# Gate and up products of the feed-forwards with tokens stationary and two weight blocks streamed together, on one Trainium2 core

## The chip, the core and the metric

The kernel runs on one core of a Trainium2 chip. The metric is the device time of one execution in microseconds. TensorE (PE) multiplies, VectorE (DVE) and ScalarE (ACT) do the elementwise work, SyncE (SP) issues the weight loads. All data is float32.

## What is computed

The reference runs two blocks on 256 tokens of width 1024. The first is a mixing layer with a mixture of 64 experts. The second has two layers, each with two feed-forwards (four in all, width 2816) around a mixer. The change touches the feed-forwards alone:

```python
def swiglu(x, w_gate, w_up, w_down):
    return (jax.nn.silu(x @ w_gate) * (x @ w_up)) @ w_down

x = layer_norm(alpha * x + 0.5 * swiglu(x, ffn_w_gate[l, 0], ffn_w_up[l, 0], ffn_w_down[l, 0]), ln_g[l, 0], ln_b[l, 0])
...
x = layer_norm(alpha * x + 0.5 * swiglu(x, ffn_w_gate[l, 1], ffn_w_up[l, 1], ffn_w_down[l, 1]), ln_g[l, 2], ln_b[l, 2])
```

## The kernel before

The order of the stages is fixed in the code: the first block (`Front`, `Experts`), then `ffn(0)`, `conv`, `ffn(1)`, `ffn(2)`, `lstm`, `ffn(3)`. Every engine has its own instruction list, and semaphores with fixed counts tie the lists together.

A feed-forward goes over its 2816 features in 11 chunks (`NFC`) of 256. SP loads the gate and the up weights of a chunk, 1 MB each, into two neighbouring slots of a ring of eight (`load`, L1189, `ffn`, L1196); a slot is free again when PE has counted it in `spent`.

Gate and up are not multiplied block by block. The 1024 inputs, the 256 features and the 256 tokens are each halved, and seven products of half-size blocks take the place of eight (a Winograd scheme). DVE makes the sums of weight blocks that this needs (`weight_sums`, L1748, four operations of 512 columns for each 1 MB of weights, into one of five slots of `N.sums`), and the sums of tokens once for each feed-forward (`token_sums`, L1775). On PE, `product(c, p)` (L1246) does product `p` of chunk `c`, for gate (`which` 0) and up (`which` 1), in four steps over the inputs. Its weight block of 128 x 128 is the stationary operand and the 128 tokens are streamed, so its result has features on the partitions and tokens in the columns. A chunk is `plain(c)` (L1265: products 1 and 2, which need no sums) and `mixed(c)` (L1273: products 3, 5, 7, 6 and 4). Even chunks use PSUM banks 4 to 7, odd ones banks 0 to 3; the upper half of the bank of product 1 stays unused.

Behind PE, `keep` on ACT (L1554) copies product 1 to SBUF. `post` on DVE (L1788, seven operations of 256 columns) puts the products together into `N.cb`, ACT takes `Silu` of the gate half (L1565), and `hidden` on DVE (L1812) multiplies it with the up half into `N.hT`, which has features on the partitions, as the down product needs it. `hidden_sums` (L1816) makes the sums for down.

`down(c, p)` (L1278) has seven products too, each of one matmul with 512 columns of down weights streamed, summed over the chunks in PSUM banks 0 to 6. At the start of a feed-forward PE turns the normalised rows (`turn`, L1229), runs `plain(0)`, `turn` of the second half, and `plain(1)`, and waits for the token sums before `mixed(0)`.

The other stages use PE with other shapes, among them `group` (L1328, weights stationary, 256 tokens streamed), `token_group` (L1448, tokens stationary, 256 weight columns streamed), `turn_p` (L1344, sixteen transposes of 128 x 128) and `turn_o` (L1361, four).

Of the kernel before, what the change touches and what calls it, by code (L numbers as in the profile page):

```python
# [12 lines left out]
P = 128  # L13
# [1120 lines left out]
def sum_slot(n, x):  # L1134
    return (SUM_AT[n] + x) % SUMS


def sum_before(n, x):
    order = [(m, y) for m in range(4) for y in range(FPOS)]
    for m, y in reversed(order[:order.index((n, x))]):  # L1140
        if sum_slot(m, y) == sum_slot(n, x):
            return m, y


def whole(K, M, E, N, X, Y, out):

    nc, ps, sem, dram, h = K.nc, K.ps, K.sem, K.dram, K.h
    names = ("spent", "used", "sum", "post", "hsum", "tx", "lone", "kept", "act", "hid", "bank", "mv", "root", "zn", "turned", "xt_v", "xt_a", "rows", "sumsq", "stored",
# [3 lines left out]
    cs = {n: sem("c_" + n) for n in ("qx", "gate", "pad", "b", "xs_mm", "xmax", "xp", "xt_mm", "xt_out", "xo_mm", "xo_out",  # L1152
                                     "xy_mm", "xy_out")}
    ls = {n: sem("l_" + n) for n in ("qx", "gates", "na", "lf", "em_in", "em", "row", "pad", "conv", "silu", "va", "og", "xs_mm",
                                     "xmax", "xp", "xt_mm", "xt_out", "xo_mm", "xo_out", "xy_mm", "xy_out", "bc_mm", "col_mm",
# [29 lines left out]
    with nc.Block() as block:  # L1185
# [42 lines left out]
        def _(pe):  # L1228
# [107 lines left out]
            def scores(a, layer):  # L1336
                pe.wait_ge(a["qx"], 2)
                for n in range(TT * XH):
                    t, hh = divmod(n, XH)
                    mm = pe.matmul(ps[:, 4 + n // 2, (n % 2) * NM:(n % 2 + 1) * NM], X.qx[:, hh, t * P:(t + 1) * P],  # L1340
                                   K.memk[:, layer, hh, :], start=True, stop=True)
                mm.then_inc(a["xs_mm"], 1)

            def turn_p(a):  # L1344
                pe.wait_ge(a["xp"], TT * XH)
# [4 lines left out]
                i.then_inc(a["xt_mm"], 1)  # L1350

            def attend(a, layer):
                pe.wait_ge(a["xt_out"], 1)
# [5 lines left out]
                mm.then_inc(a["xo_mm"], 1)  # L1359

            def turn_o(a):  # L1361
                pe.wait_ge(a["xo_out"], 1)
# [3 lines left out]
                i.then_inc(a["xy_mm"], 1)  # L1366
# [17 lines left out]
            def conv():  # L1384
# [6 lines left out]
                scores(cs, 0)  # L1391
                group(at + 3, 3)
                group(at + 4, 0)
                turn_p(cs)
# [4 lines left out]
                attend(cs, 0)  # L1399
                pe.wait_ge(cs["gate"], 2)  # L1400
                group(at + 7, 3)
                turn_o(cs)
# [5 lines left out]
                def tail(n):  # L1408
                    if n == 0:
                        pe.wait_ge(cs["xy_out"], 1)  # L1410
# [4 lines left out]
            def lstm():  # L1415
# [11 lines left out]
                scores(ls, 1)  # L1427
# [3 lines left out]
                turn_p(ls)  # L1431
# [4 lines left out]
                attend(ls, 1)  # L1436
# [22 lines left out]
                turn_o(ls)  # L1459
# [7 lines left out]
                pe.wait_ge(ls["xy_out"], 1)  # L1467
# [51 lines left out]
        def _(a):  # L1519
# [28 lines left out]
            def ffn(n, j, first=False):  # L1548
# [26 lines left out]
            def exps(q):  # L1575
                a.wait_ge(q["xmax"], 1)
                for n in range(TT * XH):
                    a.activation(X.xp[:, n, :], ps[:, 4 + n // 2, (n % 2) * NM:(n % 2 + 1) * NM], ACT.Exp, bias=X.xmx[:, n:n + 1],
                                 scale=SC, accum_out=X.xsum[:, n:n + 1]).then_inc(q["xp"], 1)

            def p_out(q):
                a.wait_ge(q["xt_mm"], 1)
                a.activation(X.xpT[:, :, :, :].rearrange("p n m t -> p (n m t)"), ps[:, 4:8, :].rearrange("p b n -> p (b n)"),
                             ACT.Copy).then_inc(q["xt_out"], 1)

            def conv():
# [6 lines left out]
                exps(cs)  # L1593
                gate(1)
                p_out(cs)
# [4 lines left out]
            def lstm():  # L1600
# [6 lines left out]
                exps(ls)  # L1607
                p_out(ls)
# [36 lines left out]
        def _(v):  # L1645
# [139 lines left out]
            def ffn(n, j):  # L1785
# [62 lines left out]
            def queries(q, bank, at):  # L1848
                v.wait_ge(s["spent"], at + 1)
                src = ps[:, bank, :].rearrange("p (j t) -> p j t", j=2)  # L1850
                v.tensor_copy(X.qx[:, 0::2, :], src[0:64, :, :]).then_inc(q["qx"], 1)
                v.tensor_copy(X.qx[:, 1::2, :], src[64:128, :, :]).then_inc(q["qx"], 1)

            def highest(q):
                v.wait_ge(q["xs_mm"], 1)
                c(v.tensor_reduce(X.xmx[:, :], ps[:, 4:8, :].rearrange("p b (n m) -> p (b n) m", n=2), AX.X, ALU.max))
                v.tensor_scalar(X.xmx[:, :], X.xmx[:, :], -SC, None, ALU.mult).then_inc(q["xmax"], 1)

            def attended(q):
                v.wait_ge(q["xp"], TT * XH)  # L1860
                c(v.reciprocal(X.xsum[:, :], X.xsum[:, :]))
                v.wait_ge(q["xo_mm"], 1)
                v.tensor_tensor(X.xo[:, :, :].rearrange("p t (h e) -> p (t h) e", h=XH),
                                ps[:, 4, :].rearrange("p (n e) -> p n e", e=XD), mid(X.xsum[:, :], XD), ALU.mult).then_inc(q["xo_out"], 1)

            def turned_out(q):
                v.wait_ge(q["xy_mm"], 1)
                v.tensor_copy(X.mixT[:, 6:8, :], ps[:, 5, :].rearrange("p (m t) -> p m t", m=2)).then_inc(q["xy_out"], 1)

            def conv():  # L1870
# [3 lines left out]
                queries(cs, 0, at)  # L1874
# [19 lines left out]
                highest(cs)  # L1894
                product(1)
                product(2)
                attended(cs)
                gated(0)
                turned_out(cs)
# [6 lines left out]
            def lstm():  # L1906
                at = AT_LSTM
                rows(4)
                queries(ls, 1, at)
# [43 lines left out]
                highest(ls)  # L1953
# [5 lines left out]
                attended(ls)  # L1959
# [3 lines left out]
                turned_out(ls)  # L1963
# [217 lines left out]
```

## Time and profile before

| what | value |
|---|---|
| median of 3 runs | 2258.3 us (2258.16 to 2258.77) |
| the profiled execution: its own time / its span | 2258.04 us / 2256.0 us |
| PE busy | 1840.8 us, 82% |
| DVE busy | 859.8 us, 38% |
| ACT busy | 213.9 us, 9% |
| PE on L1257 (gate and up), sum of its four groups | 583.1 us, 4928 instructions |
| PE on L1284 (down), sum of its four groups | 293.6 us, 616 instructions |

The busy time of a group counts the overlap of its pipelined instructions once, so the mean duration of one instruction is longer than the time that it adds; the latter is read from the distance between starts. A line number is a line of the kernel before. "Granted clock" or PEclk is TensorE's clock as a share of its full 2.4 GHz.

### The profile page before, as it was taken

Reading aid. Unit: us, or ns where it says so; the run is one execution under the profiler, and the core shown is the slowest. Engines: PE = TensorE matmul, PEld = TensorE weight load, DVE = VectorE, ACT = ScalarE, POOL = GpSimd, SP = SyncE. Lnnn points to the kernel's source line nnn. Section 1 sums busy time; section 2 is a strip of 40 time slices with the busy share of each in tenths; the row PEclk is TensorE's granted clock in tenths of the full one; section 3 lists DMA queues with packets and bytes.
Section 4 is the critical chain, followed back from the end, with each engine's and each line's share of the span. In section 5 each row is a group of like instructions: output and inputs, shape, how many; then the busy total and the mean of one; then the engine's idle time right before and its main releaser. Section 6 shows DMA issues by size and latency. Waiting matters only on the chain.

```text
span 2256.0 us, 26121 instructions
## 1 busy us (share of the span) xinstructions
PE 1840.8 (82%) x11348; PEld 1220.6 (54%) x11348; DVE 859.8 (38%) x1804; ACT 213.9 (9%) x407; POOL 17.9 (1%) x41
## 2 busy tenths in 40 slices
PE   8997556666656666565699999999999999989997
PEld 6764222222222222122299658699579946858973
DVE  2223111110111111110276742476776766347675
ACT  2320000000000000000110011000010002201000
POOL 1100000000000000000000000000000000000000
PEclk9998788888888887778899999999999999999999
DMA  9257999999999999999955543365545544315550
GB/s 277 96 227 289 427 428 427 428 428 427 428 426 428 428 427 428 428 428 428 376 179 167 190 150 130 113 205 177 179 148 170 187 149 149 112 56 187 178 187 27
DMA packets 183338, 604.62 MB, mean 268 GB/s; under 512 B 17773, under 2 KB 135975, under 8 KB 159159
## 3 DMA queue, kind: packets, MB, share of 16 engines
q1 hardware_dynamic: 177600, 595.51, 68.2%
q10 hardware_dynamic: 5623, 7.42, 1.0%
q8 instruction: 91, 1.49, 0.3%
q14 instruction: 24, 0.20, 0.0%
HBM read 601.86 MB, written 1.05 MB: 267 GB/s over the span
## 4 chain that ended last, share of the span: by engine, by line
PE 63%; DMA 30%; DVE 3%; SPq 3%; issue 1%; ACT 1%; ACTq 0%; DVEq 0%
PE banks L1257 24%; PE banks L1284 11%; DMA e_W<-in_expert_w_up 10%; DMA e_W<-in_expert_w_down 10%; DMA e_W<-in_expert_w_gate 9%; PE banks L889 6%; PE banks L1332 5%; PE banks L897 3%; PE banks L1376 3%; PE banks L1452 2%; PE banks L198 2%; SPq L143 1%; SPq L869 1%; DMA x_ring<-in_ffn_w_up 1%; PE banks L393 1%
## 5 line engine op out<-in xcount | busy, mean ns | idle before, releaser
L889 PE MATMUL banks<-e_W,e_xT 128*32 128x512 f32 x2048 | 288.8, 727 | 191.1 <-DMA e_W<-in_expert_w_up 103.4
L889 PEld LDWEIGHTS banks<-e_W,e_xT 128*32 128x32 f32 x2048 | 79.9, 131 | 387.8 <-issue 386.5
L897 PE MATMUL banks<-e_W,e_hT 128*32 128x512 f32 x960 | 136.8, 734 | 135.2 <-DMA e_W<-in_expert_w_down 135.2
L1257 PE MATMUL banks<-x_xs,x_sums 128*128 128x128 f32 x2112 | 243.0, 275 | 0.0
L1257 PEld LDWEIGHTS banks<-x_xs,x_sums 128*128 128x128 f32 x2112 | 239.4, 192 | 0.0
L1257 PE MATMUL banks<-x_xT,x_ring 128*128 128x128 f32 x1408 | 168.1, 279 | 8.5 <-DVE x_xT L1672 6.8
L1257 PEld LDWEIGHTS banks<-x_xT,x_ring 128*128 128x128 f32 x1408 | 164.0, 195 | 9.5 <-DVE x_xT L1672 7.5
L897 PEld LDWEIGHTS banks<-e_W,e_hT 128*32 128x32 f32 x960 | 37.9, 132 | 223.3 <-issue 223.3
L1059 DVE TENSOR_TENSOR c_h<-c_h,banks 128x1024 f32<-128x1024 f32 x32 | 39.1, 1221 | 305.2 <-PE banks L917 305.2
L1284 PE MATMUL banks<-x_sums,x_hs 128*128 128x512 f32 x264 | 125.0, 592 | 0.0
L1332 PE MATMUL banks<-x_xT,x_ring 128*128 128x256 f32 x544 | 121.6, 385 | 1.6 <-DVE x_xT L1672 1.6
L1055 DVE TENSOR_TENSOR e_xT<-banks,e_fng 128x512 f32<-128x512 f32 x32 | 20.6, 685 | 250.1 <-PE banks L877 250.1
L1332 PEld LDWEIGHTS banks<-x_xT,x_ring 128*128 128x128 f32 x544 | 104.4, 193 | 17.4 <-DVE x_xT L1672 2.0
L1083 DVE TENSOR_TENSOR e_hid<-e_act,banks 128x512 f32<-128x512 f32 x16 | 11.0, 688 | 247.5 <-PE banks L889 247.5
L1257 PE MATMUL banks<-x_xT,x_sums 128*128 128x128 f32 x704 | 86.2, 276 | 2.6 <-DVE x_xs L1783 2.6
L1257 PE MATMUL banks<-x_xs,x_ring 128*128 128x128 f32 x704 | 85.8, 275 | 0.0
L1284 PEld LDWEIGHTS banks<-x_sums,x_hs 128*128 128x128 f32 x264 | 50.2, 190 | 63.1 <-issue 63.1
L1257 PEld LDWEIGHTS banks<-x_xT,x_sums 128*128 128x128 f32 x704 | 82.1, 192 | 3.4 <-DVE x_xs L1783 3.4
L1257 PEld LDWEIGHTS banks<-x_xs,x_ring 128*128 128x128 f32 x704 | 82.1, 192 | 0.0
L1284 PE MATMUL banks<-x_ring,x_hT 128*128 128x512 f32 x176 | 81.4, 592 | 0.0
L1801 DVE TENSOR_TENSOR x_us<-x_p,banks 128x256 f32<-128x256 f32 x44 | 18.5, 420 | 156.4 <-PE banks L1257 156.4
L917 PE MATMUL banks<-e_y,e_mixT 128*128 128x512 f32 x128 | 61.3, 622 | 18.3 <-ACT e_y L1024 17.1
(455 smaller groups left out, 2017.8 us busy)
## 6 DMA issues: line engine op xcount, KB each, us to landing
e_W<-in_expert_w_gate SPq DMA_DIRECT2D x64, 2048.0 KB, 20.9
e_W<-in_expert_w_up SPq DMA_DIRECT2D x64, 2048.0 KB, 20.6
e_W<-in_expert_w_down SPq DMA_DIRECT2D x64, 2048.0 KB, 21.5
x_ring<-in_ffn_w_gate SPq DMA_DIRECT2D x44, 1024.0 KB, 5.5
x_ring<-in_ffn_w_up SPq DMA_DIRECT2D x44, 1024.0 KB, 7.7
x_ring<-in_ffn_w_down SPq DMA_DIRECT2D x44, 1024.0 KB, 5.0
x_ring<-in_w_in_mlstm SPq DMA_DIRECT2D x13, 1024.0 KB, 5.2
x_ring<-in_w_in_conv SPq DMA_DIRECT2D x10, 1024.0 KB, 5.1
```

The source lines that it names most:

```text
L143: sp.dma_start(dst, src).then_inc(ld["params"], 16)
L198: i = pe.matmul(o, lhs(k), rhs(k), start=(k == 0), stop=(k == KD - 1))
L393: pe.matmul(ps[:, 4 + 2 * t + n, :], M.yT[:, k, t * P:(t + 1) * P], K.wout[:, k, n * 512:(n + 1) * 512], start=(k == 0), stop=False)
L889: i = pe.matmul(ps[SLOT * j:SLOT * (j + 1), b, :], E.xT[:, x, k, SLOT * j:SLOT * (j + 1)], E.W[:, slot0 + j, k * DE:(k + 1) * DE], start=( ...
L897: i = pe.matmul(ps[SLOT * j:SLOT * (j + 1), 2 + c, :], E.hT[:, f, SLOT * j:SLOT * (j + 1)], E.W[:, slot0 + j, f * D + c * 512:f * D + (c + ...
L917: i = pe.matmul(ps[:, 6 - 2 * t + c, :], E.mixT[:, x, t, :], E.y[:, c * 512:(c + 1) * 512], start=True, stop=True)
L1059: return v.tensor_tensor(K.h[:, t, :], K.h[:, t, :], ps[:, 6 - 2 * t:8 - 2 * t, :].rearrange("p b n -> p (b n)"), ALU.add)
L1257: mm = pe.matmul(ps[:, bank, lo + which * P:lo + (which + 1) * P], a, b, start=(k == 0), stop=(k == 3))
L1284: mm = pe.matmul(ps[:, DB[p], :], a, b, start=(c == 0), stop=(c == NFC - 1))
L1332: mm = pe.matmul(ps[:, bank, f2 * S:(f2 + 1) * S], w8(i)[:, k, f2 * P:(f2 + 1) * P], N.xT[:, k, :], start=(k == 0), stop=(k == KD - 1))
L1376: mm = pe.matmul(yb(t, m), X.mixT[:, 2 * kk + k2, t * P:(t + 1) * P], w2(at + n)[:, k2, m * 512:(m + 1) * 512], start=(n == 0 and k2 == 0) ...
L1452: mm = pe.matmul(ps[:, bank, t * FC:(t + 1) * FC], N.xT[:, k, t * P:(t + 1) * P], w8(i)[:, k, :], start=(k == 0), stop=(k == KD - 1))
```

## The change

In gate and up, tokens become the stationary operand and weights the streamed one. Where the blocks of gate and up lie in neighbouring slots, one instruction streams both (256 columns in two runs of 128); where the pair crosses the end of the ring (8 slots, raw weights) or of `N.sums` (5 slots, sums), two instructions of 128 columns remain. The results have tokens on the partitions. `hidden` writes its product in place of `N.act`, PE transposes it in four blocks (`turn_hid`) into a free bank (`hid_bank`), and ACT copies it to `N.hT` (`hid_out`). `turn_hid(c - 2)` stands behind `mixed(c)`, and the last two stand in the down products. The semaphores of the memory attention in the two mixers become one set, `xs`, for both layers, with counts that go on; their order and places stay.

The core of the diff:

```diff
+def hid_bank(c):
+    return 7 if c >= NFC - 2 else 4 if c % 2 == 0 else 0
...
-                    for which in range(2):
-                        i = at + 2 * c + which
-                        w, m = w8(i), N.sums[:, sum_slot(n, 2 * c + which), :, :].rearrange("p j (k f) -> p j k f", k=4)
+                    i, raw = at + 2 * c, p in (1, 2, 4)
+                    places = (sum_slot(n, 2 * c), sum_slot(n, 2 * c + 1))
+                    one = (i + 1) % RING == i % RING + 1 if raw else places[1] == places[0] + 1
+                    for which in (None,) if one else range(2):
+                        ring = slice(i % RING, i % RING + 2) if one else slice((i + which) % RING, (i + which) % RING + 1)
+                        slots = slice(places[0], places[0] + 2) if one else slice(places[which], places[which] + 1)
+                        o = ps[:, bank, lo:lo + 2 * P] if one else ps[:, bank, lo + which * P:lo + (which + 1) * P]
+                        if raw:
+                            w = W[:, ring, :].rearrange("p s (k f) -> p s k f", k=KD)
+                        else:
+                            m = N.sums[:, slots, :, :].rearrange("p s j (k f) -> p s j k f", k=4)
                         for k in range(4):
-                            a, b = {1: (w[:, k, 0:P], N.xT[:, k, t0]), 2: (w[:, 4 + k, 0:P], N.xT[:, 4 + k, t0]),
-                                    3: (m[:, 3, k, :], N.xT[:, 4 + k, t1]), 4: (w[:, 4 + k, P:FC], N.xs[:, 3, k, :]),
-                                    5: (m[:, 0, k, :], N.xs[:, 0, k, :]), 6: (m[:, 1, k, :], N.xs[:, 1, k, :]),
-                                    7: (m[:, 2, k, :], N.xs[:, 2, k, :])}[p]
-                            mm = pe.matmul(ps[:, bank, lo + which * P:lo + (which + 1) * P], a, b, start=(k == 0), stop=(k == 3))
-                        if p == 1 and which:
-                            mm.then_inc(s["lone"], 1)
-                        if p == 6:
-                            mm.then_inc(s["used"], 1)
-                        if p == 4:
-                            mm.then_inc(s["spent"], 1)
+                            x = {1: N.xT[:, k, t0], 2: N.xT[:, 4 + k, t0], 3: N.xT[:, 4 + k, t1], 4: N.xs[:, 3, k, :], 5: N.xs[:, 0, k, :],
+                                 6: N.xs[:, 1, k, :], 7: N.xs[:, 2, k, :]}[p]
+                            if raw:
+                                b = w[:, :, k + 4 * (p != 1), P * (p == 4):P * (p == 4) + P]
+                            else:
+                                b = m[:, :, {3: 3, 5: 0, 6: 1, 7: 2}[p], k, :]
+                            mm = pe.matmul(o, x, b, start=(k == 0), stop=(k == 3))
+                    if p == 1:
+                        mm.then_inc(s["lone"], 1)
+                    if p == 6:
+                        mm.then_inc(s["used"], 2)
+                    if p == 4:
+                        mm.then_inc(s["spent"], 2)
+
+                def turn_hid(c):
+                    pe.wait_ge(s["hid"], NFC * n + c + 1)
+                    if c < NFC - 2:
+                        pe.wait_ge(s["kept"], (NFC + 1) * n + c + 3)
+                    if c == NFC - 1:
+                        pe.wait_ge(s["hidT"], NFC * n + c)
+                    for b in range(4):
+                        mm = pe.transpose(ps[:, hid_bank(c), b * P:(b + 1) * P], N.act[:, c % 2, b, :], K.ident[:, :])
+                    mm.then_inc(s["hid_mm"], 1)
 
                 def plain(c):
                     wait_chunk(pe, at + 2 * c)
                     wait_chunk(pe, at + 2 * c + 1)
                     if c >= 2:
                         pe.wait_ge(s["post"], NFC * n + c - 1)
+                    if c >= 4:
+                        pe.wait_ge(s["hidT"], NFC * n + c - 3)
                     product(c, 1)
                     product(c, 2)
...
                 for c in range(2, NFC):
                     plain(c)
                     mixed(c)
+                    turn_hid(c - 2)
                 pe.wait_ge(s["post"], NFC * n + NFC - 1)
+                pe.wait_ge(s["hidT"], NFC * n + NFC - 3)
                 for c in range(2):
...
                 pe.wait_ge(s["post"], NFC * n + NFC)
+                pe.wait_ge(s["hidT"], NFC * n + NFC - 2)
                 for c in range(2):
                     for p in (3, 7, 4):
                         down(c, p)
+                turn_hid(NFC - 2)
                 for c in range(2, NFC - TAIL):
                     wait_down(c)
                     for p in (1, 2, 6, 5, 3, 7, 4):
                         down(c, p)
+                    if c == 3:
+                        turn_hid(NFC - 1)
                 for c in range(NFC - TAIL, NFC):
                     wait_chunk(pe, at + 2 * NFC + c)
+                pe.wait_ge(s["hidT"], NFC * n + NFC)
...
+                def hid_out(c):
+                    a.wait_ge(s["hid_mm"], NFC * n + c + 1)
+                    a.activation(N.hT[:, c, :, :].rearrange("p b t -> p (b t)"), ps[:, hid_bank(c), :], ACT.Copy).then_inc(s["hidT"], 1)
+
                 keep(0)
                 keep(1)
                 for c in range(NFC):
+                    if c >= 2:
+                        hid_out(c - 2)
                     a.wait_ge(s["post"], NFC * n + c + 1)
-                    if c >= 2:
-                        a.wait_ge(s["hid"], NFC * n + c - 1)
                     a.activation(N.act[:, c % 2, :, :], N.cb[:, c % 2, :, 0, :], ACT.Silu).then_inc(s["act"], 1)
                     if c < NFC - 2:
                         keep(c + 2)
                     if c == 2:
                         load_rows(j + 1)
+                hid_out(NFC - 2)
+                hid_out(NFC - 1)
...
                 def hidden(cc):
                     v.wait_ge(s["act"], NFC * n + cc + 1)
-                    v.tensor_tensor(N.hT[:, cc, :, :], N.act[:, cc % 2, :, :], N.cb[:, cc % 2, :, 1, :], ALU.mult).then_inc(s["hid"], 1)
+                    v.tensor_tensor(N.act[:, cc % 2, :, :], N.act[:, cc % 2, :, :], N.cb[:, cc % 2, :, 1, :], ALU.mult).then_inc(s["hid"], 1)
 
                 def hidden_sums(cc):
-                    v.wait_ge(s["hid"], NFC * n + cc + 1)
+                    v.wait_ge(s["hidT"], NFC * n + cc + 1)
...
-            def scores(a, layer):
-                pe.wait_ge(a["qx"], 2)
+            def scores(layer):
+                pe.wait_ge(xs["qx"], 2 * (layer + 1))
...
```

## Rows read from the trace of the kernel before

**Rows 1.** The page: span, busy time of the engines, busy tenths in 40 slices

```profile
span 2256.0 us, 26121 instructions
PE 1840.8 (82%) x11348; PEld 1220.6 (54%) x11348; DVE 859.8 (38%) x1804; ACT 213.9 (9%) x407; POOL 17.9 (1%) x41
...
PE   8997556666656666565699999999999999989997
...
PEclk9998788888888887778899999999999999999999
```

**Rows 2.** Chain of waits, from 1150 us: start, us, what

```profile
1447.51 3.84 PE banks L1257 x32
...
1456.54 130.69 PE banks L1257 x1168
1587.24 63.53 PE banks L1284 x148
...
1656.64 5.47 PE banks L1257 x32
```

**Rows 3.** The page's costliest groups: the largest of L1257

```profile
L1257 PE MATMUL banks<-x_xs,x_sums 128*128 128x128 f32 x2112 | 243.0, 275 | 0.0
```

**Rows 4.** Windows, PE: stretch, busy (instructions), granted clock, DMA share, GB/s

```profile
1500.00:1550.00 50.00, 50.00 (x451) 1.00 0.59 190
...
1376.50:1378.30 1.80, 1.80 (x18) 1.00 0.45 36
...
1659.00:1661.00 2.00, 2.00 (x12) 0.50 1.10 349
```

**Rows 5.** Timeline, DVE, the first operation of post in chunks 3 and 10 of ffn(1)

```profile
1499.73 0.42 DVE L1801 TENSOR_TENSOR x_us<-x_p,banks 128x256 f32<-128x256 f32 x1 [4.44 <-PE banks L1257]
...
1587.27 0.42 DVE L1801 TENSOR_TENSOR x_us<-x_p,banks 128x256 f32<-128x256 f32 x1 [2.58 <-PE banks L1257]
```

**Rows 6.** Chain of waits: matmuls of 256 streamed columns, weights (L1332) and tokens (L1452) stationary

```profile
1378.44 13.81 PE banks L1332 x64
...
1949.62 13.82 PE banks L1452 x64
```

**Rows 7.** Timeline, PE: transposes in the conv stage, with what follows them

```profile
1376.53 1.91 PE L1348 MATMUL banks<-c_ident,x_xp 128*128 128x128 f32 x16
1378.28 2.97 PE L1332 MATMUL banks<-x_xT,x_ring 128*128 128x256 f32 x13
```

**Rows 8.** Timeline, PE, 70 to 75 us: matmuls that stream four runs of 128

```profile
71.97 1.88 PE L274 MATMUL banks<-w_wkvb,w_kvT 128*128 128x512 f32 x4
```

**Rows 9.** Timeline, DVE and ACT, behind the end of chunk 3 of ffn(1)

```profile
1501.72 0.41 DVE L1810 TENSOR_TENSOR x_cb<-x_us,banks 128x256 f32<-128x256 f32 x1
...
1507.12 0.68 DVE L1814 TENSOR_TENSOR x_hT<-x_act,x_cb 128x512 f32<-128x512 f32 x1
...
1501.51 0.39 ACT L1557 ACTIVATE x_p<-banks 128x256 f32<-128x256 f32 x1 [11.22 <-PE banks L1257]
...
1502.44 0.63 ACT L1565 ACTIVATE x_act<-x_cb 128x512 f32<-128x512 f32 x1 [0.54 <-DVE x_cb L1810]
```

**Rows 10.** Timeline, end of ffn(1): last DVE sum for the down product of chunk 2, that product, ACT's next copy

```profile
1595.98 0.29 DVE L1825 TENSOR_TENSOR x_hs<-x_hT,x_hs 128x128 f32<-128x128 f32 x1
...
1599.09 1.88 PE L1284 MATMUL banks<-x_ring,x_hT 128*128 128x512 f32 x4
...
1637.92 0.60 ACT L1571 ACTIVATE x_pd<-banks 128x512 f32<-128x512 f32 x1 [47.58 <-PE banks L1284]
```

**Rows 11.** Timeline, PE: the start of ffn(2) and of mixed(0)

```profile
1656.64 5.47 PE L1257 MATMUL banks<-x_xT,x_ring 128*128 128x128 f32 x32 [2.44 <-DVE x_xT L1672]
...
1662.82 3.74 PE L1257 MATMUL banks<-x_xT,x_ring 128*128 128x128 f32 x32
1667.30 2.05 PE L1257 MATMUL banks<-x_xT,x_sums 128*128 128x128 f32 x16 [0.75 <-DVE x_xs L1783]
```

More of the change, by code:

```diff
@@ L1147, in whole @@
     nc, ps, sem, dram, h = K.nc, K.ps, K.sem, K.dram, K.h
-    names = ("spent", "used", "sum", "post", "hsum", "tx", "lone", "kept", "act", "hid", "bank", "mv", "root", "zn", "turned", "xt_v", "xt_a", "rows", "sumsq", "stored",
+    names = ("spent", "used", "sum", "post", "hsum", "tx", "lone", "kept", "act", "hid", "hid_mm", "hidT", "bank", "mv", "root", "zn", "turned", "xt_v", "xt_a", "rows", "sumsq", "stored",
              "ld_lstm")
@@ L1151, in whole @@
     arrived = [sem(f"s_arrived{n}") for n in range(RING)]
[L1152 to L1155, printed above, removed]
+    xs = {n: sem("x_" + n) for n in ("qx", "xs_mm", "xmax", "xp", "xt_mm", "xt_out", "xo_mm", "xo_out", "xy_mm", "xy_out")}
+    cs = {n: sem("c_" + n) for n in ("gate", "pad", "b")}
+    ls = {n: sem("l_" + n) for n in ("gates", "na", "lf", "em_in", "em", "row", "pad", "conv", "silu", "va", "og", "bc_mm", "col_mm",
                                      "col", "wt", "masked", "sc_mm", "pt", "num_mm", "hv", "hroot", "ogg", "y", "y_mm", "y_out")}
@@ L1341, in scores, with turn_p @@
                                    K.memk[:, layer, hh, :], start=True, stop=True)
-                mm.then_inc(a["xs_mm"], 1)
-            def turn_p(a):
-                pe.wait_ge(a["xp"], TT * XH)
+                mm.then_inc(xs["xs_mm"], 1)
+            def turn_p(layer):
+                pe.wait_ge(xs["xp"], TT * XH * (layer + 1))
                 for n in range(TT * XH):
@@ L1349, in turn_p, with attend @@
                                          X.xp[:, n, m * P:(m + 1) * P], K.ident[:, :])
-                i.then_inc(a["xt_mm"], 1)
-            def attend(a, layer):
-                pe.wait_ge(a["xt_out"], 1)
+                i.then_inc(xs["xt_mm"], 1)
+            def attend(layer):
+                pe.wait_ge(xs["xt_out"], layer + 1)
                 for n in range(TT * XH):
@@ L1358, in attend, with turn_o @@
                                        start=(m == 0), stop=(m == 1))
-                mm.then_inc(a["xo_mm"], 1)
-            def turn_o(a):
-                pe.wait_ge(a["xo_out"], 1)
+                mm.then_inc(xs["xo_mm"], 1)
+            def turn_o(layer):
+                pe.wait_ge(xs["xo_out"], layer + 1)
                 for m in range(2):
@@ L1390, in conv @@
                 group(at + 2, 2)
-                scores(cs, 0)
+                scores(0)
                 group(at + 3, 3)
                 group(at + 4, 0)
-                turn_p(cs)
+                turn_p(0)
                 pe.wait_ge(cs["gate"], 1)
@@ L1398, in conv @@
                 group(at + 6, 2)
-                attend(cs, 0)
+                attend(0)
                 pe.wait_ge(cs["gate"], 2)
                 group(at + 7, 3)
-                turn_o(cs)
+                turn_o(0)
                 pe.wait_ge(cs["pad"], 2)
@@ L1430, in lstm @@
                 group(at + 4, 1)
-                turn_p(ls)
+                turn_p(1)
                 pe.wait_ge(ls["pad"], 1)
@@ L1573, in ffn, with exps, p_out @@
                 norm(j + 1)
-            def exps(q):
-                a.wait_ge(q["xmax"], 1)
+            def exps(layer):
+                a.wait_ge(xs["xmax"], layer + 1)
                 for n in range(TT * XH):
                     a.activation(X.xp[:, n, :], ps[:, 4 + n // 2, (n % 2) * NM:(n % 2 + 1) * NM], ACT.Exp, bias=X.xmx[:, n:n + 1],
-                                 scale=SC, accum_out=X.xsum[:, n:n + 1]).then_inc(q["xp"], 1)
-            def p_out(q):
-                a.wait_ge(q["xt_mm"], 1)
+                                 scale=SC, accum_out=X.xsum[:, n:n + 1]).then_inc(xs["xp"], 1)
+            def p_out(layer):
+                a.wait_ge(xs["xt_mm"], layer + 1)
                 a.activation(X.xpT[:, :, :, :].rearrange("p n m t -> p (n m t)"), ps[:, 4:8, :].rearrange("p b n -> p (b n)"),
-                             ACT.Copy).then_inc(q["xt_out"], 1)
+                             ACT.Copy).then_inc(xs["xt_out"], 1)
             def conv():
@@ L1592, in conv @@
                 gate(0)
-                exps(cs)
+                exps(0)
                 gate(1)
-                p_out(cs)
+                p_out(0)
                 gate(2)
@@ L1606, in lstm @@
                 a.activation(X.em[:, :], X.em[:, :], ACT.Exp, scale=-1.0).then_inc(ls["em"], 1)
-                exps(ls)
-                p_out(ls)
+                exps(1)
+                p_out(1)
                 for g in range(6):
@@ L1846, in ffn, with queries, highest, attended @@
                 merged(n, j + 1, 0.5 / ALPHA, at + FPOS)
-            def queries(q, bank, at):
+            def queries(layer, bank, at):
                 v.wait_ge(s["spent"], at + 1)
                 src = ps[:, bank, :].rearrange("p (j t) -> p j t", j=2)
[L1851 to L1855, printed above, removed]
+                v.tensor_copy(X.qx[:, 0::2, :], src[0:64, :, :]).then_inc(xs["qx"], 1)
+                v.tensor_copy(X.qx[:, 1::2, :], src[64:128, :, :]).then_inc(xs["qx"], 1)
+            def highest(layer):
+                v.wait_ge(xs["xs_mm"], layer + 1)
                 c(v.tensor_reduce(X.xmx[:, :], ps[:, 4:8, :].rearrange("p b (n m) -> p (b n) m", n=2), AX.X, ALU.max))
-                v.tensor_scalar(X.xmx[:, :], X.xmx[:, :], -SC, None, ALU.mult).then_inc(q["xmax"], 1)
-            def attended(q):
-                v.wait_ge(q["xp"], TT * XH)
+                v.tensor_scalar(X.xmx[:, :], X.xmx[:, :], -SC, None, ALU.mult).then_inc(xs["xmax"], 1)
+            def attended(layer):
+                v.wait_ge(xs["xp"], TT * XH * (layer + 1))
                 c(v.reciprocal(X.xsum[:, :], X.xsum[:, :]))
-                v.wait_ge(q["xo_mm"], 1)
+                v.wait_ge(xs["xo_mm"], layer + 1)
                 v.tensor_tensor(X.xo[:, :, :].rearrange("p t (h e) -> p (t h) e", h=XH),
[L1864 to L1868, printed above, removed]
+                                ps[:, 4, :].rearrange("p (n e) -> p n e", e=XD), mid(X.xsum[:, :], XD), ALU.mult).then_inc(xs["xo_out"], 1)
+            def turned_out(layer):
+                v.wait_ge(xs["xy_mm"], layer + 1)
+                v.tensor_copy(X.mixT[:, 6:8, :], ps[:, 5, :].rearrange("p (m t) -> p m t", m=2)).then_inc(xs["xy_out"], 1)
             def conv():
@@ L1893, in conv @@
                 product(0)
-                highest(cs)
+                highest(0)
                 product(1)
                 product(2)
-                attended(cs)
+                attended(0)
                 gated(0)
-                turned_out(cs)
+                turned_out(0)
                 gated(1)
@@ L1962, in lstm @@
                 values(0)
-                turned_out(ls)
+                turned_out(1)
                 values(1)
```

20 lines of the change are left out of this document (10 added, 10 removed).

## The prediction

> **What bounds the kernel now.** The page comes first, for which engine is full and where [rows 1]. PE is busy 82% of the span; in the 40 slices it is at 9 tenths in most of the second half (slices 20 to 39, where all four feed-forwards lie), at a granted clock of 9 tenths or more. The first half runs at 5 to 6 tenths and belongs to the experts, which the change leaves alone. Next comes the chain of waits, for who sets the end there [rows 2]. In ffn(1) it is PE for 130.69 us at L1257 and then 63.53 us at L1284 without another name between: PE never waits once `mixed(0)` has begun. The page's group says the same for the largest form: no idle time before 2112 instructions [rows 3]. The windows show the clock at 1.00 there, thus 2.4 GHz, and PE busy for all of 50 us [rows 4]. So each instruction that PE gains or loses in a feed-forward goes into the time one for one, and work on DVE or ACT counts only where it makes PE wait.
>
> A duration can't be used for PE: an instruction is recorded as 275 ns long but they overlap [rows 3]. I use the distance between starts. `post` starts as a chunk of gate and up ends; from chunk 3 to chunk 10 of ffn(1) it moves from 1499.73 to 1587.27 [rows 5], 12.506 us for each chunk. A chunk is 7 products x 2 weights x 4 steps = 56 matmuls, each two instructions for float32 (4928 of them in 44 chunks), so 112 instructions: **111.66 ns each with 128 columns**.
>
> **Removed and added on PE.**
>
> 1. The merged matmuls. The trace has two sorts of 256 streamed columns with no wait inside: 64 in 13.81 us with weights stationary and 64 in 13.82 us with tokens stationary [rows 6]; the second is the changed product's own arrangement. That is **215.8 ns**, against 2 x 111.66 = 223.3 ns for the two it replaces: 7.5 ns saved for each merged instruction.
> The streamed operand is new in one way: two runs of 128, a ring slot apart. Bounds: if that costs all that the merging saves, 0; if it went at half of a 512-column instruction (63.53 us / 148 / 2 = 214.6 ns) [rows 2], 8.7 ns. The nearest row has four runs of 128 in 512 columns: four overlapping instructions span 1.88 us [rows 8]; less the 0.59 us that the last of them lasts, three distances make 1.29 us, 430 ns each, the same as the 429.3 ns of contiguous ones. So the runs cost nothing, and I take 7.5 ns.
> How many are merged: raw blocks (products 1, 2, 4) lie in the ring at AT_FFN + 2c, and AT_FFN is 0, 47, 80, 130. Only ffn(1) has odd places, and there chunks 0, 4 and 8 cross the end: 41 of 44 chunks merge, with 3 x 4 x 2 = 24 instructions each, 984. Sums (products 3, 5, 6, 7) lie at SUM_AT + 2c modulo 5; the pair crosses where that is 4, at two chunks of each feed-forward: 36 of 44 merge, with 32 each, 1152. Together **2136 merged instructions**; the other 656 stay at 128 columns and 111.66 ns.
> Of these, the 16 of `plain(1)` in each feed-forward lie in the gap in which PE waits for the token sums (0.75 us idle before `mixed(0)`) [rows 11] and gain nothing, and the 16 of `plain(0)` gain little where the clock is low. That leaves about 2056 x 7.5 ns = **15.5 us gained**.
>
> 2. The transposes. `turn_hid` is four transposes of 128 x 128 in each of 44 chunks, one instruction each: 176. The sixteen of `turn_p` start at 1376.53 and the matmul behind them at 1378.28 [rows 7]: 1.75 us, **109.4 ns each**, and the matmuls behind go on at their pace (13.81 us for 64) [rows 6], so changing over costs nothing. 176 x 109.4 ns = **19.3 us lost**. All of it lies in the full part of PE's list. Bounds: 107.3 ns (a quarter of the 429.3 of 512 columns) and the 272 ns that one lasts alone (below).
> The Trainium skill (TensorE: Matmul & The Clock Gate, Part 4: PE-mode transpose) gives about 275 ns for a transpose in one kernel's context. A single record here agrees; by 275 ns for each the sum would lose 48 us instead of 19. The same section says that transposes don't count as activity for the clock. In this trace the clock stays at 1.00 through 1.8 us of them [rows 4], and `turn_hid` lasts a quarter of that.
>
> **New waits, and what covers them.** `turn_hid(c - 2)` needs `hidden(c - 2)`, which ends 7.4 + 0.7 us after its chunk [rows 5, 9], while PE comes to it 25 us after: 17 us of cover. It needs `keep(c)`, done some 2.4 us into the chunk. Behind its waits stands all of PE's list. `plain(c)` from c = 4 needs `hid_out(c - 4)`, done a chunk before. On ACT, `hid_out` (a copy of 512 columns from PSUM, 0.60 us by `x_pd`) [rows 10] stands ahead of `Silu`; ACT's list then is `keep` at about 2.2 us behind the end of the chunk (now 1.8, plus 0.44 for the transposes) [rows 9], 0.39 us, `hid_out` 0.60 us, and `Silu` from about 3.3 us where it now starts at 2.7. `hidden` comes at 7.4 us, behind eight weight sums, so 3.4 us of cover remain. 44 copies add 26 us to ACT, hidden. DVE's work keeps its count and sizes. In down, the sums that chunk 2 needs end 2.8 us ahead of it [rows 10], and PE now comes 0.9 us later; `hid_out(9)` and (10) come long before ACT's next work at 1637.92. The gate slot is given back with the up slot, 0.9 us later; the ring holds four chunks, 50 us, and the DMA share is 0.59 [rows 4]. The attention's semaphores move nothing. All these I cost at nothing.
>
> **The sum.** Lost 19.3, gained 15.5: **+3.8 us**. As a check by chunks: a fully merged one lasts 56 x 215.8 ns + 0.44 us = 12.52 us against 12.51. The profiled execution has 2258.0 us (span 2256.0), so 2261.8; it stands 0.3 us below the median of the runs, so the forecast for the median is **2262.1 us**. 0.2% is 4.5 us, about what a measurement of this kernel can tell from no change: the forecast lies inside it, near its slower edge.
>
> **Rivals.**
>
> - *The clock at the stage starts lands elsewhere.* `plain(0)` took 3.84 us in ffn(1) and 5.47 us in ffn(2) [rows 2], where the clock was 0.50 for a part [rows 4]: 1.63 us for one low stretch behind the gap between stages. The stages now start up to 1 us later each, so a low stretch may fall on other work. For it: only some starts are low now. Against: the three runs lie within 0.6 us. One more low start (the point from which it decides) gives +5.4, **2263.7 us, slower**, 20%; one fewer gives +2.2, 2260.5, no change, 17%. To be faster, it would have to spare five low stretches, with the better bound of the merged ones besides (3.8 - 5 x 1.63 - 2.5 = -6.9, 2251.4 us): 3%.
> - *The transposes' loads are exposed.* `turn_hid` is the one place in the loop where loads stand behind new waits. If each time the first load were not pulled ahead, one record of about 0.14 us would be paid, up to 44 x 0.14 = 6.2 us: +10, 2268.3 us, slower. Against: `plain` has four waits now and its chunk still runs at 111.66 ns. 5%.
> - *Two runs cost like two instructions.* Then the change doesn't do what it says, the gain is 0, and the time +19.3, 2277.6 us. Against: rows 8. 3%.
> - *Transposes don't overlap among matmuls* and take 272 ns each, 47.9 us, as by the skill's figure: +32, 2290 us. Against: sixteen in 1.75 us [rows 7]. 2%.
>
> **How the numbers follow.** The forecast with its own spread (+2.5 to +5) has 50%, of which 4 parts lie above +4.5. Slower: 20 + 5 + 3 + 2 + 4 = 34%. Faster: 3%. Within 0.2%: the rest, 46 + 17 = 63%. The range: below, one low start fewer, the better bound of the merged ones (1.2 ns x 2056 = 2.5 us at most, of which I take half) and part of a second low start, 2258.6; above, two more low starts (+7.1) and a part of the exposed loads, 2266.5.
>
> **What would show it.** Chunks of gate and up 12.52 us apart where merged, 12.76 us where the sums are split; 64 merged instructions in 13.8 us; four transposes in 0.44 us with no idle time before them; no wait of PE on `x_act` or on ACT's copies into `x_hT`; ACT busy 26 us more; the starts of gate and up adding to 2136 x 215.8 + 656 x 111.66 ns = 534 us where they now add to 550. It would be wrong if PE showed idle time inside a feed-forward, if a merged instruction was not near 216 ns, or if the stage starts together moved by more than 1 us.

## The result, and the profile after

| | before | changed |
|---|---|---|
| median, first set (9 runs each) | 2258.3 us | 2263.8 us (2262.6 to 2266.0) |
| median, second set (21 and 11 runs) | 2259.0 us | 2263.7 us (2261.2 to 2266.2) |
| profiled execution: own time / span | 2258.04 / 2256.0 us | 2262.59 / 2260.7 us |

The ratio is 1.0023 in the first set, 95% interval [1.0014, 1.0032], and 1.0019 [1.0010, 1.0028] in the second. The changed kernel is slower by 4.7 to 5.5 us where 3.8 were forecast, inside the range and at the edge of what counts as no change: both medians lie just beyond the 4.5 us (0.2%) that the prediction drew, on the slower side, to which it gave 34%. The forecast of +3.8 us lies inside both intervals, so what is beyond it, 0.9 to 1.7 us, is not told from nothing by either set alone.

The page of the changed kernel, for the rows of before in [rows 1]:

```profile
span 2260.7 us, 22285 instructions
PE 1848.7 (82%) x9388; PEld 1166.3 (52%) x9388; DVE 859.9 (38%) x1804; ACT 233.1 (10%) x451; POOL 17.6 (1%) x41
...
PE   8997556666555666656699999999999999989997
...
PEclk9999788887878888877799999999999999999999
```

PE has 1960 instructions fewer: merging takes away 2136 and the transposes add 176. ACT's 44 copies into `x_hT` last 26.1 us by their own records, as forecast, but ACT is busy only 19 us more, since a copy's record overlaps those of its neighbours. DVE's work is as it was. PE stays the only full engine.

The chain of waits of the changed kernel in ffn(1), chunks 3 to 5 with the transposes around them, for [rows 2, 5]:

```profile
1487.36 0.44 PE banks L1285 x4
1487.80 12.09 PE banks L1270 x56
1499.89 0.44 PE banks L1285 x4
1500.33 12.27 PE banks L1270 x80
1512.59 0.44 PE banks L1285 x4
1513.03 12.09 PE banks L1270 x56
1525.12 0.44 PE banks L1285 x4
```

L1270 is gate and up, L1285 `turn_hid`. Fully merged chunks have 56 instructions and take 12.09 us, 215.9 ns each. Chunk 4, whose raw blocks cross the ring's end, has 80 and takes 12.27. Four transposes take 0.44 us. PE is on this chain without a break. A merged chunk with its transposes lasts 12.53 us, against 12.51 before. ACT's timeline behind chunk 3, and the last DVE operation before the next chunk's `post`, for [rows 9]:

```profile
1502.15 0.38 ACT L1589 ACTIVATE x_p<-banks 128x256 f32<-128x256 f32 x1 [11.20 <-PE banks L1270]
...
1503.02 0.60 ACT L1593 ACTIVATE x_hT<-banks 128x512 f32<-128x512 f32 x1 [0.49 <-issue]
1503.51 0.62 ACT L1601 ACTIVATE x_act<-x_cb 128x512 f32<-128x512 f32 x1
...
1507.31 0.68 DVE L1852 TENSOR_TENSOR x_act<-x_act,x_cb 128x512 f32<-128x512 f32 x1
```

The copy into `x_hT` stands between `keep` and `Silu` and pushes `Silu` back to 3.6 us behind the start of `post` (it was 2.7). Behind chunk 3, in both kernels, ACT also issues loads of rows between `keep` and what follows it; behind chunk 4, where it issues none, the figures are 2.9 and 2.4 us. `hidden` still comes at 7.4 us, behind the weight sums, as it did. So the cover that was claimed holds.

**Where the 4.7 us of the two profiles come from.** The chain can be cut at two marks in every feed-forward: the first instruction of `mixed(0)`, and DVE's first addition of down products to `c_h`. The first row is the first mark's time from the start of the span, the others are the stretches between marks, all in us.

| stretch | before | changed | difference | by the sum |
|---|---|---|---|---|
| to `mixed(0)` of ffn(0) | 1132.08 | 1132.07 | 0.0 | 0 |
| ffn(0), from `mixed(0)` | 194.25 | 195.18 | +0.93 | +0.91 |
| conv, and the start of ffn(1) | 130.21 | 130.19 | 0.0 | 0 |
| ffn(1) | 194.25 | 195.60 | +1.35 | +1.33 |
| start of ffn(2) | 16.51 | 16.22 | -0.29 | -0.12 |
| ffn(2) | 194.25 | 195.18 | +0.93 | +0.91 |
| lstm, and the start of ffn(3) | 186.20 | 187.08 | +0.88 | -0.12 |
| ffn(3) | 194.25 | 195.18 | +0.93 | +0.91 |

"By the sum" is 44 transposes x 109.4 ns = 4.81 us less 7.5 ns for each instruction merged behind `plain(1)`: 520, in ffn(1) 464. The starts merge 16 in `plain(0)`, 0.12 us. The four feed-forwards give +4.14 us where 4.06 were worked out, and with the starts of ffn(1) and ffn(2) +3.8. The rest of the 4.7, +0.9 us where -0.1 was due, lies in lstm, where the diff changes nothing but names of semaphores. There the two chains read, before first:

```profile
1868.04 0.67 PE banks L1233 x4
...
1870.80 9.83 PE banks L1422 x32
1880.63 20.92 PE banks L1332 x96
```

Then the changed kernel:

```profile
1870.94 1.13 PE banks L1236 x4
...
1873.47 1.08 issue
1874.55 9.91 PE banks L1454 x32
1884.46 20.92 PE banks L1364 x96
```

The same four transposes take 1.13 us instead of 0.67, and the start of the gates' matmuls is 3.61 us behind them, where it was 2.76. The windows show why. Before:

```profile
1869.00:1870.00 1.00, 0.15 (x2) 0.80 1.10 346
...
1874.00:1876.00 2.00, 2.00 (x6) 0.50 0.05 14
1876.00:1878.00 2.00, 2.00 (x10) 0.90 0.92 348
```

Changed (columns as in [rows 4]):

```profile
1870.00:1871.00 1.00, 0.06 (x1) 0.55 1.09 355
1870.00:1872.00 2.00, 1.06 (x5) 0.53 1.09 354
...
1878.00:1880.00 2.00, 2.00 (x6) 0.50 0.31 100
1880.00:1882.00 2.00, 2.00 (x10) 0.91 0.96 322
```

The clock is at 0.50, the level of 1.2 GHz, behind PE's idle gap in both. Before, the low stretch begins behind the transposes, at about 1869.6 (0.80 in a window of 1 us is 0.4 us at 0.50), and ends at about 1876.4. In the changed kernel it begins at about 1870.1, ahead of the transposes, so that it catches them too, and lasts to about 1880.4: 10.3 us instead of 6.8, and to 9.4 us behind the first of the transposes instead of 8.4.

### The profile page after: what moved, and what is told of

Its sections match the earlier page's. It is cut to its first block, busy times and chain, and to the rows that moved or that the text cites. A ratio compares the mean times of both kernels' runs of the same rounds, so it can differ in the third digit from the quotient of the medians.

```text
span 2260.7 us, 22285 instructions
## 1 busy us (share of the span) xinstructions
PE 1848.7 (82%) x9388; PEld 1166.3 (52%) x9388; DVE 859.9 (38%) x1804; ACT 233.1 (10%) x451; POOL 17.6 (1%) x41
## 4 chain that ended last, share of the span: by engine, by line
PE 63%; DMA 30%; DVE 3%; SPq 3%; issue 1%; ACT 1%; ACTq 0%; DVEq 0%
PE banks L1270 23%; PE banks L1309 11%; DMA e_W<-in_expert_w_up 10%; DMA e_W<-in_expert_w_down 10%; DMA e_W<-in_expert_w_gate 9%; PE banks L889 7%; PE banks L1364 5%; PE banks L897 3%; PE banks L1408 2%; PE banks L1484 2%; PE banks L198 2%; SPq L143 1%; SPq L869 1%; PE banks L1285 1%; DMA x_ring<-in_ffn_w_up 1%
## 5 line engine op out<-in xcount | busy, mean ns | idle before, releaser
L1270 PE MATMUL banks<-x_sums,x_xs 128*128 128x256 f32 (+1 forms) x1248 | 236.5, 347 | 0.0
L1270 PEld LDWEIGHTS banks<-x_sums,x_xs 128*128 128x128 f32 x1248 | 207.7, 191 | 22.3
L1270 PE MATMUL banks<-x_ring,x_xT 128*128 128x256 f32 (+1 forms) x752 | 163.8, 372 | 8.1 <-DVE x_xT L1710 6.8
L1270 PEld LDWEIGHTS banks<-x_ring,x_xT 128*128 128x128 f32 x752 | 135.5, 194 | 25.3 <-DVE x_xT L1710 7.5
L1364 PEld LDWEIGHTS banks<-x_xT,x_ring 128*128 128x128 f32 x544 | 104.2, 193 | 17.3 <-issue 3.1
L1270 PE MATMUL banks<-x_sums,x_xT 128*128 128x256 f32 (+1 forms) x416 | 84.0, 348 | 3.1 <-DVE x_xs L1821 3.1
L1270 PE MATMUL banks<-x_ring,x_xs 128*128 128x256 f32 (+1 forms) x376 | 83.3, 366 | 0.0
L1270 PEld LDWEIGHTS banks<-x_sums,x_xT 128*128 128x128 f32 x416 | 69.7, 191 | 12.2 <-DVE x_xs L1821 4.7
L1270 PEld LDWEIGHTS banks<-x_ring,x_xs 128*128 128x128 f32 x376 | 67.5, 190 | 8.2
```

The source lines that it names most:

```text
L1270: mm = pe.matmul(o, x, b, start=(k == 0), stop=(k == 3))
L1364: mm = pe.matmul(ps[:, bank, f2 * S:(f2 + 1) * S], w8(i)[:, k, f2 * P:(f2 + 1) * P], N.xT[:, k, :], start=(k == 0), stop=(k == KD - 1))
```

## The experiments

Two theories stand against each other for the 0.9 to 1.7 us beyond the sum. One: the clock at stage starts, which depends on when a stage starts and not on what the change does in the feed-forwards. The other: a cost inside, of the transposes (exposed loads) or the merged instructions. Ten kernels were run.

**The changed kernel again** (no edit).

> The changed kernel itself, for a second profile and more times. If the stages' clock is what lies between the sum of +3.8 us and the measured +5.5, this profile shows gate and up, the transposes and down at the same distances between starts as the first one (12.53 us a merged chunk, 0.44 us four transposes), and differs from it only at the stage starts, where the granted clock is 0.50, by up to 2 us. If a wait inside the feed-forwards were behind it, a chunk longer than 12.8 us would be seen. Time 2263 to 2265 us.

Measured: 2263.7 us, 2261.2 to 2266.2; ratio 1.0019 [1.0010, 1.0028]. Inside the feed-forwards nothing moved. The chain, first the same four lines of ffn(1), then the start of ffn(2) and of lstm:

```profile
1487.30 0.44 PE banks L1285 x4
1487.74 12.09 PE banks L1270 x56
1499.83 0.44 PE banks L1285 x4
1500.27 12.27 PE banks L1270 x80
...
1658.82 3.72 PE banks L1270 x16
...
1869.42 0.67 PE banks L1236 x4
...
1872.55 9.17 PE banks L1454 x32
```

In the first profile the start of ffn(2) was this:

```profile
1658.88 5.19 PE banks L1270 x16
```

So one program, started 0.06 us apart at this place, takes 3.72 us in one execution and 5.19 in another. At the start of lstm this execution lost no more than the kernel before (0.67 and 9.17 us, against 0.67 and 9.83); its low stretch fell on the start of ffn(3) instead, 5.41 us where the first profile has 3.72:

```profile
2039.47 5.41 PE banks L1270 x16
```

From ffn(2)'s end to `mixed(0)` of ffn(3) it is 187.16 us, against 187.08 in the first profile and 186.20 before. That is the clock theory's sign. But this is the quickest of its eleven executions, 2.4 us below their median, and stands only 3.2 us above the profile of before; so the profiles don't show where the median execution has its surplus.

**Merging without transposes.** `turn_hid` and `hid_out` go, and with them the turning of the gated units.

```diff
-                    turn_hid(c - 2)
...
-                        hid_out(c - 2)
...
-                    v.tensor_tensor(N.act[:, cc % 2, :, :], N.act[:, cc % 2, :, :], N.cb[:, cc % 2, :, 1, :], ALU.mult).then_inc(s["hid"], 1)
+                    v.tensor_tensor(N.hT[:, cc, :, :], N.act[:, cc % 2, :, :], N.cb[:, cc % 2, :, 1, :], ALU.mult).then_inc(s["hid"], 1)
```

> The merged matmuls without the transposes and ACT's copies (left out: the turning of the gated units, so down gets them unturned). By the sum: 19.3 us less than the changed kernel and 15.5 less than the one before, thus about 2243 to 2245 us (the clock at stage starts may move it by 2 us). A merged chunk lasts 12.09 us. If the merged instructions gained nothing (two runs cost like two instructions), it would be at 2258. If the transposes cost more than their 0.44 us a chunk through exposed loads (+0.14 us each time), it would be 25 us below the changed kernel, at 2238.

Measured: 2242.2 us, ratio 0.9925 [0.9911, 0.9938]. In the profile, ffn(0) lasts from 1132.59 to 1322.94 between its marks:

```profile
1132.59 126.79 PE banks L1270 x648
...
1322.94 0.69 DVE c_h L1726
```

That is 190.35 us, 3.90 less than before (520 x 7.5 ns = 3.90) and 4.83 less than the changed kernel (44 x 109.4 ns = 4.81). The gain of merging is real and of the size forecast. By the median the run is 16.8 us below the kernel before, 0.8 us under the expected 2243; its ffn(2) starts without a low stretch, about 1.7 us less than before.

**Each transpose twice.**

```diff
-                    for b in range(4):
+                    for b in (0, 1, 2, 3, 0, 1, 2, 3):
```

> The changed kernel with each turn made of eight transposes, the same four twice. By the sum 176 x 109.4 ns = +19.3 us: 2283. If the first four cost more than their count (a load exposed, a wait, a change of mode), then the second four cost less than the first did, which only the comparison with the run without transposes can show: the step from no transposes to four would be larger than the step from four to eight. By the sum both steps are 19.3.

Measured: 2282.1 us (2281.7 to 2282.7), ratio 1.0105 [1.0089, 1.0120]. By the medians, which come from different sets, the steps are 21.5 us (0 to 4) and 18.4 us (4 to 8), which taken alone would speak for a dear first four. The chain decides it, since it leaves the stage starts out. The group is 0.87 us for eight:

```profile
1493.70 0.87 PE banks L1285 x8
1494.58 12.09 PE banks L1270 x56
```

Its ffn(0) lasts from 1133.08 to 1333.06, 199.98 us. The steps are 4.83 us and 4.80 us for each 44 transposes: no load, wait or change of mode is paid ahead of the first. The theory of a cost inside the feed-forwards falls here.

**No pair merged.**

```diff
-                    one = (i + 1) % RING == i % RING + 1 if raw else places[1] == places[0] + 1
+                    one = False
```

> The changed kernel with every pair of blocks in two instructions of 128 columns: tokens stationary and transposes stay, merging is gone. By the sum it is 16 us slower than the changed kernel, 2279 to 2280 us, and each chunk lasts 12.94 us (112 x 111.66 ns + 0.44). If the gain came from holding the tokens, and not from the wider instruction, it would stay at 2264.

Measured: 2279.3 us, ratio 1.0091 [1.0076, 1.0107]. The chunk:

```profile
1493.25 12.51 PE banks L1270 x112
1505.76 0.44 PE banks L1285 x4
```

112 instructions in 12.51 us is 111.7 ns, the same as with weights stationary. So exchanging the operands gives nothing, and the whole gain comes from the width.

**Every pair merged.** A pair that crosses the end takes slots 0 and last, gate first, so that one instruction streams both with a long step.

```diff
 def sum_slot(n, x):
-    return (SUM_AT[n] + x) % SUMS
+    at = SUM_AT[n] + x
+    if x < 2 * NFC and (at - x % 2) % SUMS == SUMS - 1:
+        at += 1 - 2 * (x % 2)
+    return at % SUMS
...
+                        slots = slice(places[0], places[0] + 2) if places[1] == places[0] + 1 else slice(0, SUMS, SUMS - 1)
```

The ring's slots are exchanged in the same way, by loading up ahead of gate there.

> The changed kernel with the slots of a pair that crosses the end of the ring or of the sums exchanged (gate in slot 0, up in the last one), so that every pair goes in one instruction, its two runs several slots apart. By the sum 328 instructions more are merged, x 7.5 ns = 2.5 us less than the changed kernel: 2261.3. If far runs cost something, it stays at 2264. Still slower than the kernel before in both cases, by 3 us by the sum.

Measured: 2260.6 us (2259.7 to 2262.4), ratio 1.0009 [1.0000, 1.0018]; 2 to 3 us less than the changed kernel by the ratios, where 2.5 were expected. Chunk 4 of ffn(1), which took 12.27 us:

```profile
1500.09 12.09 PE banks L1281 x56
```

Runs seven ring slots apart (four in the sums) cost as little as neighbours. It is the best form of the change, and still not faster than the kernel before.

**The kernel before, only later.** One idle transpose behind chunks 2 to 10.

```diff
                     mixed(c)
+                    pe.wait_ge(s["kept"], (NFC + 1) * n + c + 1)
+                    for b in range(1):
+                        pe.transpose(ps[:, 4 if c % 2 == 0 else 0, 256 + b * P:256 + (b + 1) * P], K.ident[:, :], K.ident[:, :])
```

> The kernel before with one idle transpose of the identity behind each of chunks 2 to 10 (36 in all, with a wait for ACT's copy of product 1 that is met long before), so that every stage starts about 1 us later, as in the changed kernel. By the count alone 36 x 109.4 ns = +3.9 us: 2262.2. If later stage starts by themselves bring more time at the low clock, it is slower than that by 1 to 2 us, 2263.5 to 2264.5, with the low stretches in the profile at the stage starts longer than before.

Measured: 2264.1 us (2262.9 to 2266.7), ratio 1.0023 [1.0014, 1.0032]; the changed kernel had 1.0019 in the same set. 36 transposes count for 3.9 us, and 5.1 were measured, with 3.9 still inside the interval (3.2 to 7.2 us). The feed-forwards grow by the count (ffn(0) from 1132.74 to 1327.97, 195.23 us, +0.98). Of the profile's surplus, 0.7 us lies ahead of ffn(0), where nothing was changed, and 0.9 us at the start of lstm, as in the changed kernel:

```profile
1871.48 1.13 PE banks L1233 x4
...
1875.09 9.89 PE banks L1425 x32
```

No product, operand or copy of the change is in this kernel, and it shows the changed kernel's surplus. So moved stage starts are enough for it. That later is worse is not shown: the stretch from ffn(2)'s end to `mixed(0)` of ffn(3), 186.20 us before, is 186.9 to 187.3 us in the profiles of all seven executions whose starts had moved, and the longest is that of the kernel without transposes, which comes there 12 us earlier. In three of them (the second profile, no transposes, all merged) the low stretch at lstm's start is 6.8 us long, as before, and the loss is at the start of ffn(3).

**Stage starts without idle gaps.** Idle matmuls of the identity (`warm`) fill PE's gaps: first at the starts of conv, lstm and ffn(2) and ahead of lstm's last transposes, in the kernel before and in the changed one; then at every stage start. They compute nothing that is used.

```diff
+            def warm(bank, count):
+                for b in range(count):
+                    pe.matmul(ps[:, bank, (b % 4) * P:(b % 4 + 1) * P], K.ident[:, :], K.ident[:, :], start=True, stop=True)
...
                 turn(j, 0)
+                warm(7 if n == 2 else 2, 6 if n == 0 else 8)
...
                 pe.wait_ge(ls["va"], 3)
+                warm(2, 28)
...
                 turn(1, t)
+                warm(7, 12 if t == 0 else 6)
...
                 turn(4, t)
+                warm(7, 12 if t == 0 else 6)
```

In the first pair, the line behind `turn(j, 0)` is `if n == 2: warm(7, 8)`.

> The kernel before with idle matmuls of the identity (two instructions of 128 columns each) in PE's gaps: 12 and 6 behind the two halves of the turned rows at the start of conv and of lstm, 8 at the start of ffn(2), 28 ahead of the last transposes of lstm. They fit into idle time (0.22 us each in gaps of 3.1, 1.6, 2.4 and 7.5 us). If low clock behind the gaps costs what the rows show, 23.35 against 20.72 us in conv, 9.83 against 6.90 in lstm, 5.47 against 3.84 in ffn(2), 28.94 against 27.48 in the output projection, then up to 8.6 us go: 2250 to 2253. If the clock there is not lifted by such work, it stays at 2258 or grows by what the idle matmuls overrun, up to 2.

Measured: 2249.5 us, ratio 0.9958 [0.9944, 0.9971], 9.1 us less, but from 2247.2 to 2253.5 in five runs.

> The same idle matmuls in the changed kernel. If the clock at stage starts is what makes the measured difference 5.5 instead of 3.8 us, then with those starts lifted the two kernels stand 3.8 us apart (within 0.7), this one at 2254 to 2257. If the rest comes from waits or transposes inside the feed-forwards, they stay 5.5 us apart.

Measured: 2257.1 us (2254.7 to 2257.9), ratio 0.9992 [0.9983, 1.0001]. The medians are 7.7 us apart, which neither theory expected. The changed kernel's profile shows two starts that this pair leaves unfilled, those of ffn(1) and ffn(3), at the low clock:

```profile
1446.59 5.47 PE banks L1274 x32
...
2036.18 5.41 PE banks L1274 x16
```

They took 3.84 and 3.72 us in the first profile. ffn(3)'s start is low in the other kernel's profile too (5.47 us), so only ffn(1)'s sets the two apart, by 1.6 us. The profiled spans, 2255.9 and 2251.0, differ by 4.9 us; the 7.7 us of the medians no profile shows. The pair is no clean comparison. Hence the second one.

> The kernel before with the idle matmuls of the earlier run and, besides, 6 at the start of ffn(0) and 8 each at those of ffn(1) and ffn(3), so that no stage start is left with an idle gap. In the earlier profile ffn(3)'s first 32 instructions took 5.47 us (3.84 at full clock) and ffn(0)'s 6.67. If every start now runs at full clock, the profile shows 3.6 to 3.9 us for each, and the time is 2246 to 2248, with less spread between runs. If low stretches only move elsewhere, it stays at 2249.5.

Measured: 2249.2 us (2245.8 to 2250.3), ratio 0.9951 [0.9937, 0.9964]. The starts of conv, ffn(1), ffn(2), lstm and ffn(3) all run at full clock; that of ffn(0) begins at the low one still and takes 4.19 us (5.47 before):

```profile
1335.20 20.96 PE banks L1337 x96
...
1444.63 3.84 PE banks L1261 x32
...
1653.76 3.84 PE banks L1261 x32
...
1866.29 7.07 PE banks L1427 x32
...
2030.45 3.84 PE banks L1261 x32
```

Before, conv's 96 took 23.35 us and the gates' 32 in lstm 9.83. The windows show the clock through what used to be the lowest gap:

```profile
1866.00:1872.00 6.00, 5.71 (x27) 1.00 0.53 155
```

The median is no lower than in the first pair (2249.5), so the three starts added here bring nothing that the medians show, and 2246 to 2248 was too much to expect. The spread, 4.5 us, did not shrink much either. What else the executions differ in wasn't resolved.

> The same in the changed kernel. With no start left at the low clock the two stand apart by the sum of the instructions, 3.8 us (within 0.8), at 2250 to 2252. If something inside the feed-forwards costs what no row shows, they stand 5.5 us or more apart.

Measured: 2253.2 us (2249.3 to 2254.0), ratio 0.9969 [0.9958, 0.9979]: **4.0 us** above the other kernel with filled gaps. Eight and five runs with such a spread would not tell 3.8 from 5.5. The profiles do: their spans are 2251.2 and 2247.7, and from `mixed(0)` of ffn(0) to the end they are 4.0 us apart, of which the feed-forwards' bodies make 4.1. The stretch from ffn(2)'s end to `mixed(0)` of ffn(3) takes 182.41 us in the changed kernel and 182.44 in the other, where 187.08 stood against 186.20. With full clock at these starts the surplus is gone, and the two stand apart by the sum, 3.8.

## Why the prediction was right

- **What bounds it.** Right: PE without a break inside the feed-forwards, so every instruction counted one for one.
- **Merged matmuls, 7.5 ns each.** Right: 3.90 us for 520 in ffn(0) of the kernel without transposes. The two runs cost nothing, as the row of four runs said, and the far runs of the last form don't either. The rival in which two runs cost like two instructions is out.
- **Transposes, 109.4 ns each.** Right twice, 4.83 and 4.80 us for 44. The rival with exposed loads and the one without overlap are out. A record of one lasts 273 ns, but they overlap, and the distance is what is paid. The Trainium skill (TensorE: Matmul & The Clock Gate, Part 4: PE-mode transpose) gives about 275 ns for one in a kernel; an estimate from that figure is 48 us for 176. The trace agrees with it as a duration, and not as a cost.
- **New waits at nothing.** Right. `Silu` came at 3.6 us behind `post`'s start where 3.3 behind the chunk's end was worked out, because ACT's issues of row loads stood in the way, and at 2.9 behind a chunk without them; the cover was ample. ACT's busy time grew by 19 us and not 26, as the records overlap.
- **Sum +3.8 us.** Right: 4.14 us in the feed-forwards' bodies less the starts' gain, and 4.0 between the kernels with filled gaps. `plain(0)` of ffn(1) crosses the ring's end and has nothing merged; the sum by stretches takes that in and comes to the same 3.8.
- **The clock.** The forecast took it as unchanged in the likeliest case, and this is the term that was mis-sized: 0.9 to 1.7 us by the medians. The rival named it, and half of what it said came true. In the first profile the price isn't that of one more low start (1.63 us): lstm's low stretch catches more, 1.0 us, and ffn(2)'s start catches 0.2 us less. In the second profile ffn(2)'s start is spared and ffn(3)'s caught, and the starts together are 0.7 us below the sum. In the first they are 0.8 us above it, just inside the 1 us that the prediction had named as the limit. That the rival's 2263.7 us is the measured median is luck: it was worked out from one whole low start more. The argument against it, that three runs lay within 0.6 us, was weak: 11 runs of one program spread over 4.9 us.

What stays open: why moving the starts lengthens the stretch from ffn(2)'s end to `mixed(0)` of ffn(3) by about 1 us, be it through lstm's low stretch or through ffn(3)'s start. The profiles show it in kernels with the change and in one without it, and not by what rule. The kernel before has one profile only, so how often its own executions lose as much isn't known.

## What to carry to other kernels

Wider instructions saved little here, where the narrow ones already overlapped their loads (a load's record lasts 192 ns, and the instructions start 111.7 ns apart): going from 128 to 256 columns gave 7.5 ns in 223, and 176 transposes ate more than 2136 such savings. Count both by distances between starts, never by durations, and compare kernels stretch by stretch between fixed marks, since the stage starts differ between executions of one program. Here the full engine had short idle gaps between stages, and filling them with unused matmuls was worth more than the whole rearrangement.

## What was not expected of the hardware

- Idle matmuls in PE's gaps made the kernel before 9.1 us faster with four places filled (2249.5 us, ratio 0.9958) and 9.8 us with seven (2249.2 us, 0.9951), each against the kernel before in its own set. Both beat the two kernels of this case; between four and seven places no difference can be told.
- A low stretch behind the same gap, in the same program, lengthened the start of ffn(2) by 1.47 us in one execution and not in another.
- A float32 instruction of 128 streamed columns is 111.7 ns from the next and a transpose of the same size 109.4 ns; at 256 columns it is 215.9 ns. The small surplus of the narrow ones is the same with either operand stationary.
